# Combining expert outputs: gated parts in float32r and a zero-one selection in place of float32 products with gate weights

**Profiler page.** One profiled execution on the slowest core, in us unless ns is written; L12 is line 12 of the kernel. 1 busy time (PEld: TensorE's weight loads), 2 busy tenths in 40 slices (PEclk: granted clock), 3 DMA queues, 4 the chain that ended last, 5 costly groups with the idle time before them and its releaser, 6 DMA issues.

```text
span 956.0 us, 20715 instructions
## 1 busy us (share of the span) xinstructions
PE 855.4 (89%) x8891; PEld 597.1 (62%) x8893; DVE 427.5 (45%) x930; ACT 332.0 (35%) x746; POOL 156.3 (16%) x168
## 2 busy tenths in 40 slices
PE   4599988996967999999996998979689999999996
PEld 3289736875544566665564984658566666665555
DVE  1348988434521233322235599861643323232224
ACT  2446415332321223232235751351422332233233
POOL 0400010000341222223300002000002222232410
PEclk9689989996998899999997998999789999999998
DMA  9964955874899999999991477563649999999961
GB/s 336 330 213 147 389 228 172 324 309 176 325 387 416 420 415 412 415 412 411 389 291 32 146 248 281 177 233 128 264 149 415 409 413 413 412 418 410 409 258 45
DMA packets 97974, 290.99 MB, mean 304 GB/s; under 512 B 24874, under 2 KB 50172, under 8 KB 80988
## 3 DMA queue, kind: packets, MB, share of 16 engines
q1 hardware_dynamic: 76566, 278.31, 74.8%
q0 software_dynamic: 18784, 9.81, 3.6%
q10 hardware_dynamic: 2534, 1.56, 0.5%
HBM read 376.19 MB, written 1.47 MB: 395 GB/s over the span
## 4 chain that ended last, share of the span: by engine, by line
PE 66%; DVE 15%; DMA 10%; ACT 6%; issue 2%; SPq 1%; ACTq 0%; DVEq 0%
PE bank L1395 16%; PE bank L1426 8%; PE bank L1438 8%; DMA ring<-in_moe_w 7%; PE bank L1061 6%; PE bank L1295 5%; PE bank L1406 5%; PE bank L1367 5%; DVE acc L1694 4%; DMA ada<-in_ada_w 2%; PE bank L1004 2%; PE bank L1338 1%; PE bank L1467 1%; ACT hT L730 1%; PE bank L1049 1%
## 5 line engine op out<-in xcount | busy, mean ns | idle before, releaser
L1923 DVE TENSOR_TENSOR hid<-bank,act 128x64 f32<-128x64 f32 x94 | 21.1, 225 | 258.3 <-ACT act L945 258.3
L1438 PE MATMUL bank<-sT,hT 128*128 128x256 f32 (+1 forms) x384 | 102.3, 393 | 0.0
L1395 PE MATMUL bank<-later,hg 128*32 128x256 f32 x1536 | 94.5, 387 | 7.4 <-DMA later<-in_moe_w 6.5
L941 ACT ACTIVATE part<-bank 128x256 f32<-128x256 f32 x94 | 36.2, 385 | 186.4 <-PE bank L1395 186.4
L1395 PE MATMUL bank<-ring,hg 128*32 128x256 f32 x1472 | 90.7, 387 | 9.0 <-DMA ring<-in_moe_w 6.7
L699 POOL DMA_INDIRECT ring<-in_moe_w,row_up x28 | 28.4, 1015 | 321.9 <-DVE row_down L1876 247.4
L1915 DVE COPY hT<-bank 32x256 f32<-32x256 f32 x188 | 78.0, 415 | 5.8 <-PE bank L1426 2.5
L1406 PEld LDWEIGHTS bank<-cst,part 128*128 128x128 f32 x376 | 49.4, 191 | 40.2 <-ACT part L941 28.7
L934 ACT ACTIVATE hT<-bank 32x256 f32<-32x256 f32 x188 | 70.9, 377 | 6.6 <-PE bank L1426 3.1
L1395 PEld LDWEIGHTS bank<-later,hg 128*32 128x32 f32 x1536 | 45.4, 111 | 44.4 <-issue 9.8
L1395 PEld LDWEIGHTS bank<-ring,hg 128*32 128x32 f32 x1472 | 44.1, 111 | 44.6 <-issue 11.6
(11 more groups left out here) (353 smaller groups left out, 1493.3 us busy)
## 6 DMA issues: line engine op xcount, KB each, us to landing
later<-in_moe_w SPq DMA_DIRECT2D x96, 1024.0 KB, 11.3
ring<-in_moe_w SPq DMA_DIRECT2D x96, 1024.0 KB, 11.0
ring<-in_ada_w SPq DMA_DIRECT2D x40, 1024.0 KB, 8.4
ring<-in_w_in SPq DMA_DIRECT2D x14, 1024.0 KB, 9.0
ada<-in_ada_w SPq DMA_DIRECT2D x8, 1024.0 KB, 17.5
ring<-in_w_out SPq DMA_DIRECT2D x8, 1024.0 KB, 9.5
wuq<-in_mla_wuq POOLq DMA_DIRECT2D x2, 768.0 KB
ring<-in_w_in SPq DMA_DIRECT2D x2, 640.0 KB, 7.7
```

The costliest lines, as they stand in the source:

```text
L941: act.activation(part[:, par, :], B[4][:, 0:256], ACT.Copy).then_inc(part_ready.sem, 1)
L1395: ins = pe.matmul(B[4][CAP * c:CAP * c + CAP, 0:256], hg[:, buf, k + c % 2, c0:c0 + CAP], w[c // 2][:, (k + c % 2) * 256:(k + c % 2) * 256 ...
L1438: ins = pe.matmul(B[r][:, j * T:j * T + T], yS[rows, q % 2, (2 * r + j) * P:(2 * r + j + 1) * P], sT[rows, q % 2, :], start=False, stop=Fa ...
```

**Timings so far.**

- median of 3 runs: 954.1 us (954.07 to 956.37)
- span of the profiled execution: 956.0 us
- PE busy: 855.4 us, 89%
- DVE busy: 427.5 us, 45%
- ACT busy: 332.0 us, 35%
- HBM over the span: 395 GB/s

**Computes.**

```python
def hier_moe(h, p):
    ...
    gate = (jax.nn.one_hot(gi[..., 0], N_GROUPS, dtype=jnp.float32)[..., None]
            * in_group[..., None, :] * gw[..., None]).reshape(lead + (N_EXPERTS,))
    hid = jax.nn.silu(jnp.einsum('bnd,edf->bnef', h, p['moe_w1'])) * jnp.einsum('bnd,edf->bnef', h, p['moe_w3'])
    return jnp.einsum('bnef,efd->bnd', hid * gate.astype(h.dtype)[..., None], p['moe_w2'])
...
    x = x + g2 * hier_moe(modulate(x, p['norm2_w'], sh2, sc2), p)
```

**Change tried.** A float32r copy of the selection matrix (ones and zeros) takes the place of the gate weights in `sT`; the gate of each slot is summed into `gate_slot`. ScalarE scales a whole quad of outputs by it and rounds it to float32r (`y_hi`); VectorE computes the same product less `y_hi` (`y_lo`). Each product of `combine` becomes two, one with each part. `yS` holds one quad instead of two, so the copies of the next quad wait for `y_lo`. Several small tiles move into the space this leaves in `hT` or into `wukv`, and a semaphore wait on `convT` becomes a step of VectorE's chain.

```diff
-        sT = sb("sT", [P, 2, T])
+        sT = sb("sT", [P, 2, T], F32R)
+        y_hi, y_lo = (sb(f"y_{part}", [P, 4 * T], F32R) for part in ("hi", "lo"))
+        gate_slot = sb("gate_slot", [P, 2])
...
-        yS = hT[:, :, :].rearrange("p (a k) t -> p a (k t)", a=2)
+        yS = hT[:, 0:4, :].rearrange("p k t -> p (k t)")
...
                 def evacuate_high(i):
...
-                    if j == 0 and q > 1:
-                        act.wait_ge(*mixed.at(l, q - 1))
+                    if j == 0 and q > 0:
+                        act.wait_ge(*ylo_ready.at(l, q))
...
+                def split_high(q):
+
+                    rows, tiles = quad_rows(q), min(QUAD * q + QUAD, NT)
+                    act.wait_ge(*sT_ready.at(l, q + 1))
+                    act.wait_ge(*ya_ready.at(l, tiles))
+                    act.wait_ge(*ys_ready.at(l, tiles))
+                    if q > 0:
+                        act.wait_ge(*mixed.at(l, q))
+                    act.activation(y_hi[rows, :], yS[rows, :], ACT.Copy, scale=gate_slot[rows, q % 2:q % 2 + 1]).then_inc(yhi_ready.sem, 1)
...
                     if i > 0:
                         evacuate_high(i - 1)
+                        if i % QUAD == 0:
+                            split_high(i // QUAD - 1)
...
                 evacuate_high(NT - 1)
+                split_high(NQ - 1)
...
                 def combine(q, r):
 
-                    rows, tiles = quad_rows(q), min(QUAD * q + QUAD, NT)
+                    rows = quad_rows(q)
                     if r == 0:
-                        pe.wait_ge(*ys_ready.at(l, tiles))
-                        pe.wait_ge(*ya_ready.at(l, tiles))
-                        pe.wait_ge(*sT_ready.at(l, q + 1))
+                        pe.wait_ge(*ylo_ready.at(l, q + 1))
                     for j in range(2):
-                        ins = pe.matmul(B[r][:, j * T:j * T + T], yS[rows, q % 2, (2 * r + j) * P:(2 * r + j + 1) * P], sT[rows, q % 2, :],
-                                        start=False, stop=False, skip_group_check=True)
+                        for y in (y_hi, y_lo):
+                            ins = pe.matmul(B[r][:, j * T:j * T + T], y[rows, (2 * r + j) * P:(2 * r + j + 1) * P], sT[rows, q % 2, :],
+                                            start=False, stop=False, skip_group_check=True)
...
                     link(dve.tensor_scalar(sT[rows, q % 2, :], B[7][rows, 0:T], cst[rows, C_SLOT + q:C_SLOT + q + 1], None, ALU.is_equal))
-                    dve.tensor_tensor(sT[rows, q % 2, :], B[7][rows, T:2 * T], sT[rows, q % 2, :], ALU.mult).then_inc(sT_ready.sem, 1)
+                    dve.scalar_tensor_tensor(std[rows, :], B[7][rows, T:2 * T], 1.0, sT[rows, q % 2, :].bitcast(F32), ALU.mult, ALU.mult,
+                                             accum_out=gate_slot[rows, q % 2:q % 2 + 1]).then_inc(sT_ready.sem, 1)
...
+                def split_low(q):
+
+                    rows = quad_rows(q)
+                    dve.wait_ge(*sT_ready.at(l, q + 1))
+                    dve.wait_ge(*yhi_ready.at(l, q + 1))
+                    dve.scalar_tensor_tensor(y_lo[rows, :], yS[rows, :], gate_slot[rows, q % 2:q % 2 + 1], y_hi[rows, :].bitcast(F32),
+                                             ALU.mult, ALU.subtract).then_inc(ylo_ready.sem, 1)
```

More of the change, by code:

```diff
@@ L61 @@
 WOUT_BANKS = (3, 6, 1, 2)
-ACT_STEPS, DVE_STEPS, DVE_FIRST = 6, 99, 3
+ACT_STEPS, DVE_STEPS, DVE_FIRST = 6, 100, 3
 W1, W3, W2 = range(3)
@@ L335, in build @@
         Sr = sb("Sr", [P, 2, NS, 256], F32R)
-        part = sb("part", [P, 2, 2 * P])
-        act1 = sb("act1", [P, 2, 2 * CAP])
-        hid = sb("hid", [P, 2, 2 * CAP])
-        sT = sb("sT", [P, 2, T])
+        sT = sb("sT", [P, 2, T], F32R)
+        y_hi, y_lo = (sb(f"y_{part}", [P, 4 * T], F32R) for part in ("hi", "lo"))
+        gate_slot = sb("gate_slot", [P, 2])
         placeT = sb("placeT", [NE, 2, T])
-        gateT = sb("gateT", [NE, T])
         owners = sb("owners", [NE, 16])
@@ L356, in build @@
         cumS = sb("cumS", [P, 2 * NE])
-        yS = hT[:, :, :].rearrange("p (a k) t -> p a (k t)", a=2)
-        r8 = part[:, :, :].rearrange("p a n -> p (a n)").rearrange("p (b s i j) -> p b s i j", b=4, s=NS, i=EG)
-        owner = sT[:, :, :].rearrange("p a t -> p (a t)").rearrange("p (q e) -> p q e", q=16)
+        yS = hT[:, 0:4, :].rearrange("p k t -> p (k t)")
+        part, act1, hid = hT[:, 4:6, :], hT[:, 6, 0:4 * CAP].rearrange("p (a n) -> p a n", a=2), hT[:, 6, 4 * CAP:8 * CAP].rearrange("p (a n) -> p a n", a=2)
+        gateT = hT[0:NE, 7, :]
+        r8 = wukv[:, 0:4, :].rearrange("p h n -> p (h n)").rearrange("p (b s i j) -> p b s i j", b=4, s=NS, i=EG)
+        owner = wukv[:, 4:8, :].rearrange("p h n -> p (h n)").rearrange("p (q e) -> p q e", q=16)
         owned = sb("owned", [P, 2, 16])
@@ L396, in build @@
         dve_chain = signal("dve_chain", DVE_STEPS, DVE_FIRST)
-        spare = sem("spare")
         init_done = sem("init_done")
@@ L413, in build @@
         vecT_psum = signal("vecT_psum")
-        par_ready = signal("par_ready")
         ada_copied = signal("ada_copied", ADA_GROUPS)
@@ L526, in build @@
         mixed = signal("mixed", NQ - 1)
-        def held(eng):
-            eng.sem_inc(spare, 1)
+        yhi_ready = signal("yhi_ready", NQ)
+        ylo_ready = signal("ylo_ready", NQ)
         block = ctx.enter_context(nc.Block())
@@ L929, in evacuate_high @@
                     q, j = i // QUAD, i % QUAD
-                    if j == 0 and q > 1:
-                        act.wait_ge(*mixed.at(l, q - 1))
+                    if j == 0 and q > 0:
+                        act.wait_ge(*ylo_ready.at(l, q))
                     act.wait_ge(*down_psum.at(l, i + 1))
                     for c in (2, 3):
-                        ins = act.activation(yS[CAP * j:CAP * j + CAP, q % 2, c * 256:c * 256 + 256],
+                        ins = act.activation(yS[CAP * j:CAP * j + CAP, c * 256:c * 256 + 256],
                                              B[5][CAP * c:CAP * c + CAP, 0:256], ACT.Copy)
                     ins.then_inc(ya_ready.sem, 1)
+                def split_high(q):
[6 more added lines that the diff above has]
+                    act.activation(y_hi[rows, :], yS[rows, :], ACT.Copy, scale=gate_slot[rows, q % 2:q % 2 + 1]).then_inc(yhi_ready.sem, 1)
                 for i in range(NT):
@@ L1575, in _ @@
                 link(dve.tensor_copy(parT[:, :], B[1][:, 0:R_END]))
-                dve.tensor_copy(convT[:, :], B[1][:, P:P + 2 * CONV_K]).then_inc(par_ready.sem, 1)
-                dve.wait_ge(*par_ready.at(l, 1))
+                link(dve.tensor_copy(convT[:, :], B[1][:, P:P + 2 * CONV_K]))
                 link(dve.tensor_tensor(modA[:, :, :], rawA[:, :, :],
@@ L1910, in evacuate_low @@
                     q, j = i // QUAD, i % QUAD
-                    if j == 0 and q > 1:
-                        dve.wait_ge(*mixed.at(l, q - 1))
+                    if j == 0 and q > 0:
+                        dve.wait_ge(*ylo_ready.at(l, q))
                     dve.wait_ge(*down_psum.at(l, i + 1))
                     for c in (0, 1):
-                        ins = dve.tensor_copy(yS[CAP * j:CAP * j + CAP, q % 2, c * 256:c * 256 + 256],
+                        ins = dve.tensor_copy(yS[CAP * j:CAP * j + CAP, c * 256:c * 256 + 256],
                                               B[5][CAP * c:CAP * c + CAP, 0:256])
                     ins.then_inc(ys_ready.sem, 1)
+                def split_low(q):
[4 more added lines that the diff above has]
+                                             ALU.mult, ALU.subtract).then_inc(ylo_ready.sem, 1)
                 for i in range(NT):
@@ L1927, in _ @@
                         evacuate_low(i - 1)
+                        if i % QUAD == 0:
+                            split_low(i // QUAD - 1)
                     if i in PIECE_AT and PIECE_AT[i][1] % 2 == 0:
@@ L1947, in _ @@
                 evacuate_low(NT - 1)
+                split_low(NQ - 1)
                 gated_residual(l, 1)
```

**Effect.** Run time went up by 0.56%.

| | before | after |
|---|---|---|
| median | 954.07 us (9 runs) | 958.3 us (9 runs) |
| ratio to the kernel before | | 1.0056, 95% interval 1.0041 to 1.0071 |
| span of the profiled execution | 956.0 us | 955.1 us |
| PE busy | 855.4 us | 832.9 us |
| DVE busy | 427.5 us | 458.3 us |

The kernel is slower, by 0.56% by the ratio with its interval and by 0.44% by the two medians. One of the nine launches of the kernel before took 2881.44 us; the median is 954.03 us without it, and the ratio leaves it out. The profiled execution after took 956.89 us, the third shortest of its nine, so the two spans hide the difference; the parts of the traces are compared instead, and experiments decide.

The account below looks back on a forecast made before the run. The prediction took TensorE and weight transfers to bound the expert stages together, hiding most saved time. Gains of 4.5 + 7 us less 3.6 us at the ends made 8 us: 946 us, stated as 947 us, range 940 to 953 us.

Parts of the forecast that it names:

- most of the saved time will not show: Expert stages: TensorE and DMA engines both nearly flat out, weights come no sooner, so most of 43 us saved stays hidden.
- A combine step gets 0.45 us shorter, 43 us in all: In each of 96 combine steps, four float32r products (0.47 us) replace two float32 ones (0.92 us).
- The stages get shorter by 4.5 us and 7 us: Expert stages: first layer gains 4.5 us over some ten tiles after its last-cited load; second layer's last tile moves up 7 us.
- the 4 us between the last bytes and the last tile: Second layer: last weights land near 925 us, last tile begins at 928.66 us, so it can move up 4 us.
- added 3 us for transfers that start earlier: Second layer: buffers come free earlier, so the last tile can move up by 3 us more.
- The ends grow by 1.8 us in each layer: Between last output copies and residual: two splits added, products shorter; 1.8 us more per layer, 3.6 us in all.
- up to 3.6 us for the two splits: Layer ends, 1024 columns: ScalarE's split up to 1.5 us, VectorE's up to 2.1 us, scaled from narrower work.
- Inside the stage the splits fit into idle time: Expert stages: the splits fit into the idle time of ScalarE and VectorE; no cost was put in the sum.
- The strongest way to the other side: Weights pace every tile to the end, only the two longer ends remain: 957.5 us; chance of slower 0.08.
- the 3.6 us behind it: Both layer ends together: 1.8 us more in each layer from the splits, net of shorter products.

**Why the forecast was wrong, and what made the kernel slower.**

The main cause of the slower time is the end of each layer. The last quad's outputs must now pass two splits, one after the other (1.15 us on ScalarE, 1.28 us on VectorE), before their products can start, and there is no other work for TensorE then. With the last quad alone combined as before, the kernel (called the one with short ends here) took 950.4 us (ratio 0.9969, 0.9956 to 0.9983) against 958.3 and 962.7 us (ratios 1.0056 and 1.0085) for the kernel as changed. By these ratios the ends cost 0.87% to 1.16%, 8 to 11 us; with products of zeros that pad TensorE's work in the stage to near its former length, the same comparison gave 8.7 us. What the change saves inside the stages does not show against that: with the full weights to load, the two stages together were no shorter in any trace.

Point by point:

- *TensorE and the transfers both run nearly flat out in the expert stage, so most of the saved time will not show.* Right, and more so than said. Leaving out every second product of the combine in the former kernel, in all quads but the last, took 38 us off TensorE and left the time at ratio 1.0022 (0.9997 to 1.0047); 16.3 us of waits for weights appeared in the second stage, which had had none. With one of the three weight matrices loaded on 16 of 128 partitions only, in both kernels, the change made the kernel 13.4 us faster (949.37 to 935.97 us), long ends and all.
- *A combine step gets 0.45 us shorter, 43 us in all.* It got 0.39 us shorter (0.92 to 0.53 us), 34 us in the 88 steps inside the stages. The forecast took the price from eight float32r products of the gather (0.94 us), but in a step of four the first takes about 0.20 us, not 0.12 us. This error did not matter.
- *The stages get shorter by 4.5 us and 7 us.* This is the first step that failed, and the larger one. From the first tile to the last, the first stage took 244.96 us before and 244.25 us after, the second 224.75 us and 226.69 us; a second execution of the kernel after had 245.23 and 226.38 us, and the kernel with short ends 469.9 us for both stages, where the kernel before had 469.7 us. So the stages gave nothing in place of 11.5 us. The forecast read the 4 us between the last bytes and the last tile as room, and added 3 us for transfers that start earlier. That was not room that a faster TensorE could take: it ran ahead earlier in the stage, waited there for weights, and arrived at the last tile no sooner. Each load is also released by the tile four places ahead, so a late tile makes late loads. The kernel with short ends is 3.0 us faster than the kernel before. Of this, 1.4 us are shorter products in its two ends (9.26 and 9.27 us against 9.97 us); the rest lies outside the stages and ends, where single executions differ by more than that. The change also moves small tiles and replaces a semaphore wait; whether that makes the rest of the kernel faster was not tested by itself.
- *The ends grow by 1.8 us in each layer.* Up to the residual that is what the traces show: 9.97 us became 11.77 us. The parts were less right than the total: the forecast allowed up to 3.6 us for the two splits and did not work out what the shorter products give back. From the start of the first split to the first product it is 2.58 us, the first split starts 0.36 us after the copies are done, and from the first product to the residual it is 0.78 us where 1.92 us had passed between copies and residual. Here the forecast failed by what comes behind, which it put at nothing. While the splits run TensorE is idle for 2.70 us, and in six of eight ends of that kind the granted clock was lower during the feature sums of the next norm, which stand on the path: 4.1 to 6.6 us in place of 3.69 us. In one launch the second layer's sums ran at granted clock 0.50 and took 6.57 us. With short ends they took 3.68 or 3.69 us each time. The Trainium skill, "TensorE: Matmul & The Clock Gate", section "What's actually happening", says that the half clock is the default and that activity lifts it. The rows agree as far as they go: at the layer ends the clock was lower only in kernels with the idle stretch (0.76 in one such window, 0.50 in another), though not behind each such stretch.
- *Inside the stage the splits fit into idle time.* Right. With short ends and steps padded to 0.87 us, splits included, the ratio was 1.0005 (0.9984 to 1.0025). In the kernel after, TensorE waits for `y_lo` (the second part of the split outputs) for 1.9 us in each stage, of some 17 us saved there. A rival explanation, that the splits and their waits in the stage eat the saving, is out.
- *The strongest way to the other side: the weights pace every tile, and only the longer ends are left, 957.5 us.* The time fell on this side, with too small a chance given to it (0.08 for slower). That the number is so near 958.3 us is in part luck: the ends cost more than twice the 3.6 us behind it, and the kernel without them is 3.0 us faster than the kernel before; timed again, the kernel after took 962.7 us.

TensorE also fell to the half clock behind waits for weights in the second stage, and the transfers thinned out after it. Here is the kernel after (`up` of the waiting tile and of the one behind it, then windows with busy times, granted clock, DMA share and GB/s):

```profile
811.91 2.71 PE L1403 MATMUL bank<-ring,hg 128*32 128x256 f32 x32 [3.40 <-DMA ring<-in_moe_w]
821.99 2.48 PE L1403 MATMUL bank<-later,hg 128*32 128x256 f32 x32
```

```profile
808.00:812.00 4.00, 0.59 (x9) 0.39 (x11) 1.16 (x3) 0.14 (x1) 0.00 (x0) 1.00 1.03 406
812.00:816.00 4.00, 4.00 (x48) 1.59 (x48) 0.00 (x0) 0.38 (x1) 0.58 (x1) 0.61 1.00 422
816.00:820.00 4.00, 4.00 (x32) 2.32 (x25) 1.14 (x4) 0.49 (x2) 1.42 (x2) 0.50 1.03 421
820.00:824.00 4.00, 4.00 (x38) 2.84 (x41) 0.83 (x2) 1.09 (x3) 0.00 (x0) 0.61 1.02 410
824.00:828.00 4.00, 4.00 (x57) 2.82 (x48) 1.06 (x3) 1.80 (x5) 1.53 (x2) 1.00 0.93 364
828.00:832.00 4.00, 4.00 (x56) 2.97 (x48) 2.89 (x5) 2.07 (x5) 0.47 (x1) 1.00 1.01 371
...
888.00:892.00 4.00, 2.97 (x28) 1.38 (x32) 0.00 (x0) 0.00 (x0) 0.04 (x1) 0.50 1.04 418
892.00:896.00 4.00, 4.00 (x40) 2.26 (x36) 0.41 (x2) 1.05 (x4) 0.80 (x1) 0.65 1.03 418
```

A wait of 3.40 us comes first, then some 10 us mostly at half clock, in which one tile takes 10.08 us, then 364 and 371 GB/s where 415 were usual. An estimate from these windows and the two at 888 to 896 us: the lower clock takes some 8 us of TensorE time in this stage, the waits for weights 6.5 us and those for `y_lo` 1.9 us, together about the 17 us that the shorter steps save there. So near half of the saving may have gone into the lower clock; that was not tested by itself, and had the clock stayed up, there may have been waits for weights in its place. It is not the cause of the loss: products of zeros that took nearly all waits for weights out of the second stage (7.0 us became 0.5 us) made the kernel with short ends 2.9 us slower, not faster.

What stays open: how the 8 to 11 us divide. Against the kernel with short ends, the two executions of the kernel after have spans longer by 6.8 and 12.7 us. Of this, 5.4 and 7.8 us lie between the start of the last tile and the reciprocal of the next norm, both layers together; 1.1 and 1.8 us lie in the stages, and 0.3 and 3.1 us elsewhere. Between the two kernels with padded steps, short ends against long, the ends differ by 5.5 us and the spans by 4.4 us, since what lies outside the ends was 1.1 us shorter. So the traces place 5.4 to 7.8 us in the ends and do not say whether the remainder belongs to the long ends or to the differences between single executions, which the timed runs average over. How much of the 5.4 to 7.8 us the lower clock costs varies too: up to the residual the ends differ by 5.0 us in both executions, and behind it by 0.4 and 2.8 us. Nor was it tried to shorten the long end in another way.

**What to carry to other kernels.**

Where a stage streams its weights at the full rate, a run with the time taken off the engine beside it, and little else changed, says what that time is worth; here 38 us were worth nothing. Work that is free inside such a stage is not free in its last step, where every added instruction is on the path: treat the last piece by the form with the fewest steps, even if its products are slower. And where a change puts an idle stretch ahead of TensorE work that nothing hides, as the 2.70 us here, reckon also with what follows at the lower clock: here 0 to 2.6 us more in a layer.

**What the runs showed of the hardware.**

- On the chain, a float32r product of 128x128 by 128x256 started 0.12 us after the one ahead of it (eight in 0.95 us), and a float32 one took 0.46 us (0.92 us for two); but four float32r products behind float32 work took 0.53 us, not 0.47 us.
- Splits of 1024 float32 columns took 1.15 us on ScalarE and 1.28 us on VectorE; the forecast had allowed 1.5 and 2.1 us by scaling narrower ones.
- Loading one of three weight matrices on 16 of 128 partitions took 7/8 of that matrix away, but in the second stage the DMA share stayed at 0.96 with 307 GB/s, against 1.02 with 415 GB/s (760 to 800 us).
- In the end where the feature sums took 6.57 us, the longest idle gap ahead of them was 2.71 us; TensorE was busy for 1.62 us (936 to 940 us) and 2.99 us (940 to 944 us) of two stretches of 4 us, and the granted clock was 1.00, 0.78 and, from 944 to 948 us, 0.50.
